# GpSimd makes the low halves of the normalized x from the third tile on, and two weight splits move at the latent joint

## The edit

At each of the three joints the low parts of tiles 0 and 1 stay on VectorE, and those of tiles 2 to 15 go to GpSimd. Before the MLPs GpSimd needs two instructions for a tile (x times the norm weight into a scratch tile, then minus the high part), where VectorE needed one; at the latent joint, which has no norm weight there, it needs one subtraction. At the latent joint VectorE's split of chunk 2 moves behind the last evacuation, that of chunk 3 to between the low parts of tiles 0 and 1; ScalarE's split of chunk 3 moves behind the square root, that of chunk 4 behind the high part of tile 0. The 40 unread matmuls of the first joint get the access pattern of the others; 20 of them had 256 columns and 20 had 264, with other strides, and now all have 264.

```diff
+        xn_full = sb("xn_full", [P, 2, T], F32, h_at + KT * T * 4)
...
+            def block_ramp(base, xn0):
+
+                for j in range(2, KT):
+                    pool.wait_ge(s.xn_hi, xn0 + j + 1)
+                    if j == 2:
+                        pool.wait_ge(s.xn_ready, xn0 + 2)
+                    if base is None:
+                        ins = pool.tensor_tensor(xnl[:, j, :], x[:, j, :], xnh[:, j, :].bitcast(F32), ALU.subtract)
+                    else:
+                        pool.tensor_scalar(xn_full[:, j % 2, :], x[:, j, :], PT[:, base + j:base + j + 1], None,
+                                           ALU.mult).then_inc(s.pool_step, 1)
+                        pool.wait_ge(s.pool_step, (KT - 2) * (xn0 // (2 * KT)) + j - 1)
+                        ins = pool.tensor_tensor(xnl[:, j, :], xn_full[:, j % 2, :], xnh[:, j, :].bitcast(F32),
+                                                 ALU.subtract)
+                    ins.then_inc(s.xn_ready, 1)
...
             squares(0, G_RGO)
+            block_ramp(PT_NORM + 2 * KT, XN_1)
             ffn(0, CS_FFN0, 8)
             squares(1, G_DQ - KT // 2)
+            block_ramp(None, XN_KV)
...
             squares(2, G_MO)
+            block_ramp(PT_NORM + 6 * KT, XN_3)
             ffn(1, CS_FFN1, 32)
...  ScalarE, block_end and block_ramp
-                    for e in range(AHEAD, 4):
+                    for e in range(AHEAD, 3 if b == 1 else 4):
                         split_c(e)
...
-                split_c(4)
+                split_c(3 if base is None else 4)
                 for j in range(KT):
...
                     ins.then_inc(s.xn_hi, 1)
+                    if base is None and j == 0:
+                        split_c(4)
...  VectorE, block_end and block_ramp
-                if split_c:
+                if split_c and b != 1:
                     split_c(2)
                 dve.wait_ge(s.chunk_used, c_last + 1)
                 evac(take(1))
                 if split_c:
-                    split_c(3)
+                    split_c(2 if b == 1 else 3)
                     inverse(n_f, rf)
...
+                def low_or_split(j):
+                    if j < 2:
+                        each(j)
+                    if b == 1 and j == 0:
+                        split_c(3)
                     if j in LO_AFTER:
                         split_c(LO_AFTER[j])
 
-                block_sum(b, base_f, each)
+                block_sum(b, base_f, low_or_split)
...  TensorE, keep_warm
-            def keep_warm(n):
+            def keep_warm():
 
                 for k in range(40):
-                    src = by_two(hh[:, k % KT, :])
-                    if n == 0 and k < 10:
-                        src = hh[:, k % KT, 0:S].rearrange("p (a t) -> p t a", a=2)
-                    elif n == 0 and k < 20:
-                        src = hh[:, k % KT, 0:S].rearrange("p (a t) -> p t a", a=4)
-                    elif n == 0 and k < 30:
-                        src = hh[:, k % KT, 0:T].rearrange("p (a t) -> p t a", a=6)
-                    columns = S if n == 0 and k < 20 else T
-                    pe.matmul(mis[2][:, 0:columns], hh[:, k % KT, 0:P], src, start=True, stop=True)
+                    pe.matmul(mis[2][:, 0:T], hh[:, k % KT, 0:P], by_two(hh[:, k % KT, :]), start=True, stop=True)
```

More of the change, by code:

```diff
@@ L410, in build @@
         s.y_step = sem("y_step")
-        s.spread_set = sem("spread_set")
+        s.pool_step = sem("pool_step")
         s.shifted = sem("shifted")
@@ L797, in _ @@
             squares(2, G_MO)
+            block_ramp(PT_NORM + 6 * KT, XN_3)
             ffn(1, CS_FFN1, 32)
             pool.wait_ge(s.chunk_used, C_FFN1 + FFN_CHUNKS - 32)
-            pool.tensor_copy(x_last[:, :, :], x[:, :, S:T].rearrange("p k b -> p b k")).then_inc(s.spread_set, 1)
+            pool.tensor_copy(x_last[:, :, :], x[:, :, S:T].rearrange("p k b -> p b k")).then_inc(s.pool_step, 1)
             pool.tensor_copy(spread[:, :, :], ident[0:NB, 0:NB].rearrange("p (b a) -> p b a", a=1)
-                             .to_broadcast([NB, NB, KT])).then_inc(s.spread_set, 1)
+                             .to_broadcast([NB, NB, KT])).then_inc(s.pool_step, 1)
             squares(3, G_END - KT // 2)
@@ L2221, in _ @@
             block_sum(N_RGO)
-            keep_warm(0)
+            keep_warm()
             ffn(C_FFN0, G_FFN0, H_FFN0, XN_1, N_X1)
             block_sum(N_F0)
-            keep_warm(1)
+            keep_warm()
             first_pair(C_DQ, G_DQ, XN_KV)
@@ L2542, in _ @@
             block_sum(N_MO)
-            keep_warm(2)
+            keep_warm()
             def turn_tail():
@@ L2587, in _ @@
             pe.wait_ge(s.acc_read, 2 * G_END)
-            pe.wait_ge(s.spread_set, 2)
+            pe.wait_ge(s.pool_step, 2 * (KT - 2) + 2)
             pe.transpose(acc[2][:, 0:P], x_last[:, :, :].rearrange("p b k -> p (b k)"), ident).then_inc(s.x_turned, 1)
```

## The program it belongs to

```python
def rms_norm(x, g):
    y = x * lax.rsqrt(jnp.mean(x * x, axis=-1, keepdims=True) + EPS)
    return y * g
...
    x = x + rms_norm(out, g[1])                                # end of a sub-layer
    f, fb = conv_ffn(rms_norm(x, g[2]), ffn_buf0[l], ...)      # the next one starts from x
    x = x + rms_norm(f, g[3])
    if l == N_A - 1:
        c, kr = shared_kv(x, pos, P['kv_in_g'], P['w_dkv'], P['kv_norm_g'])
```

## Baseline

| what | value |
| --- | --- |
| time, median of 3 runs (lowest to highest) | 2316.05 us (2315.34 to 2317.35) |
| profiled execution: its own time, its span | 2315.39 us, 2313.5 us |
| PE (TensorE matmuls) busy | 2262.2 us, 98% |
| DVE (VectorE) busy | 1572.5 us, 68% |
| ACT (ScalarE) busy | 1097.3 us, 47% |
| POOL (GpSimd) busy | 209.2 us, 9% |
| clock granted to TensorE, mean, share of full | 0.997 |

### One profiled run, no edit

How to read it: one execution, slowest core, us unless ns; L and a number is a source line. 1 busy time by engine, 2 the same in 40 slices (tenths; PEclk the granted TensorE clock), 3 DMA queues, 4 the chain that set the end, 5 groups by cost and what they waited for, 6 DMA issues and landing times.

```text
span 2313.5 us, 53624 instructions
## 1 busy us (share of the span) xinstructions
PE 2262.2 (98%) x20249; PEld 2218.4 (96%) x20249; DVE 1572.5 (68%) x2684; ACT 1097.3 (47%) x1572; POOL 209.2 (9%) x331
## 2 busy tenths in 40 slices
PE   8999999999999999999899999999999999999999
PEld 7998999999999999999888889989999999999999
DVE  6888668775576656775786567587755777567764
ACT  5588445443444434443653445354443444344444
POOL 1320120000000000002123200300000000000011
PEclk9999999999999999999999999999999999999999
DMA  8654655666656665656375733646666666666663
GB/s 252 201 174 147 214 166 164 207 192 199 192 190 187 207 196 182 205 190 198 107 198 162 238 97 119 195 139 204 190 200 194 192 186 203 196 182 207 192 198 98
DMA packets 428989, 425.83 MB, mean 184 GB/s; under 512 B 28569, under 2 KB 416145, under 8 KB 428849
## 3 DMA queue, kind: packets, MB, share of 16 engines
q1 hardware_dynamic: 423456, 415.21, 57.6%
q0 software_dynamic: 5072, 8.93, 1.2%
q10 hardware_dynamic: 352, 0.21, 0.0%
HBM read 420.86 MB, written 3.95 MB: 184 GB/s over the span
## 4 chain that ended last, share of the span: by engine, by line
PE 89%; DVE 6%; ACT 3%; issue 1%; DMA 0%; ACTq 0%; DVEq 0%
PE acc L1997 27%; PE acc L1999 27%; PE acc L1998 27%; DVE lo L1279 2%; PE acc L2350 1%; PE mis L2368 1%; PE mis L2399 1%; DVE x L1595 1%; PE mis L1997 0%; ACT hi L838 0%; PE mis L2455 0%; PE mis L2456 0%; DVE rf L1321 0%; DVE lo_ahead L1290 0%; PE mis L1998 0%
## 5 line engine op out<-in xcount | busy, mean ns | idle before, releaser
L1279 DVE TENSOR_TENSOR lo<-raw,hi 128x1024 fp32r<-128x1024 f32 x724 | 877.0, 1231 | 587.3 <-ACT hi L838 587.0
L838 ACT ACTIVATE hi<-raw 128x1024 fp32r<-128x1024 f32 x724 | 748.5, 1053 | 637.1 <-PE acc L1999 630.6
L1997 PE MATMUL acc<-xnh,hi 128*128 128x264 f32 x3536 | 980.7, 277 | 8.2 <-DVE lo L1279 7.3
L1998 PE MATMUL acc<-xnl,hi 128*128 128x264 f32 x3536 | 977.4, 276 | 0.0
L1999 PE MATMUL acc<-xnh,lo 128*128 128x264 f32 x3536 | 977.4, 276 | 0.0
L1997 PEld LDWEIGHTS acc<-xnh,hi 128*128 128x128 f32 x3536 | 669.8, 189 | 11.8 <-issue 7.3
L1998 PEld LDWEIGHTS acc<-xnl,hi 128*128 128x128 f32 x3536 | 669.8, 189 | 0.3
L1999 PEld LDWEIGHTS acc<-xnh,lo 128*128 128x128 f32 x3536 | 669.8, 189 | 0.0
L1997 PE MATMUL acc<-hh,hi 128*128 128x264 f32 x2048 | 565.6, 276 | 0.0
L1998 PE MATMUL acc<-hl,hi 128*128 128x264 f32 x2048 | 565.2, 276 | 0.0
L1999 PE MATMUL acc<-hh,lo 128*128 128x264 f32 x2048 | 565.2, 276 | 0.0
(11 more groups left out here) (395 smaller groups left out, 2073.2 us busy)
## 6 DMA issues: line engine op xcount, KB each, us to landing
raw<-in_w_ffn_g SPq DMA_DIRECT2D x192, 512.0 KB, 4.7
raw<-in_w_ffn_u SPq DMA_DIRECT2D x192, 512.0 KB, 4.5
raw<-in_w_ffn_d SPq DMA_DIRECT2D x192, 512.0 KB, 4.6
raw<-in_w_rg_in SPq DMA_DIRECT2D x64, 512.0 KB, 5.6
raw<-in_w_rg_o SPq DMA_DIRECT2D x32, 512.0 KB, 4.6
raw<-in_w_mla_o SPq DMA_DIRECT2D x32, 512.0 KB, 4.3
cpage_h<-in_cache_kv_latent SPq DMA_DIRECT2D x48, 256.0 KB, 4.9
raw<-in_w_dq SPq DMA_DIRECT2D x8, 512.0 KB, 3.8
```

The source lines that it names most:

```text
L838: act.activation(high_at(c, e)[:, :, 0:n], raw[:, c % RAW, :, 0:n], ACT.Copy).then_inc(s.hi_ready, 1)
L1279: dve.tensor_tensor(low_at(c, e)[:, :, 0:n], raw[:, c % RAW, :, 0:n], high_at(c, e)[:, :, 0:n].bitcast(F32), ALU.subtract).then_inc(s.lo_r ...
L1997: pe.matmul(out, wh, xh, start=start, stop=False)
L1998: pe.matmul(out, wh, xl, start=False, stop=False)
```

## A guess before measuring

TensorE was taken to bound the kernel, with only its waits at three joints in play: 1.5 us gained at the latent joint, 1.5 lost at each MLP joint, sum +1.5, so 2317.5 us, range 2309 to 2324.

## Timing with the edit

Run time went up by 1.3%.

The changed kernel took 2346.68 us (median of 4, 2345.56 to 2347.54) against 2315.89 us: a ratio of 1.013, 95% interval 1.0118 to 1.0141, some 31 us. The profiled execution's span is 2345.6 us, 32.1 us more than before.

The account below looks back on a forecast made before the run.

Parts of the forecast that it names:

- the size of GpSimd's tile: Before the MLPs: 0.65 us subtraction, 0.5 multiplication, 0.1 gaps, so 1.25 us a tile, about 1.5 with contention.
- the mechanism: Before the MLPs GpSimd becomes the pace and both engines get slower together; 1.5 us lost at each of two joints.
- Its own time: GpSimd's uncontended time for one tile of 264 columns before the MLPs, estimated at 1.25 us.
- The contention: Slowing of GpSimd beside VectorE before the MLPs, taking a tile from 1.25 to about 1.5 us.
- slow case: GpSimd held up throughout, 1.8 us a tile: some 5 us lost at each MLP joint, 2324 us; slower had chance 0.30.
- gave back 1 us a joint: Behind the ramp at each MLP joint, TensorE's wait of about 1 us for a weight split vanishes.
- fast case: GpSimd's tiles keep under 1.35 us, most of 12.4 us of waits goes, near 2308 us; faster had chance 0.24.
- a gain of 1.5 us: Latent joint: sum, root and reciprocal about 2 us earlier, updates of x only about 0.4; 1.5 us gained.

## Afterwards

### Why the prediction was wrong

The prediction was 2317.5 us (2309 to 2324), hardly different, and the kernel took 2346.68.

**Main cause.** At the joints before the two MLPs, the stretches in which x is updated and normalized, GpSimd makes the low parts of 14 tiles (x times the norm weight, less its rounded high part) at 2.58 us each, 36.1 us in all, while TensorE consumes a tile in 1.35 us and has to take them in order. TensorE's waits for low parts there rose from 7.4 to 25.2 us, and the two joints lost 14.6 and 15.0 us. That these low parts are the whole of it was shown by giving them back to VectorE at those two joints alone: 2316.55 us, a ratio of 1.0003 to the kernel before. With one GpSimd instruction a tile instead of two (norm weight left out) the kernel took 2318.09 us: it is the length of GpSimd's work for a tile that counts, not that GpSimd does it.

**The step that failed: the size of GpSimd's tile.** The prediction had the mechanism, GpSimd as the pace and both engines slower together, but put a tile at 0.5 us for the multiplication, 0.65 for the subtraction and 0.1 for gaps, 1.25 in all, and 1.5 with contention, worth 1.5 us lost at each joint. Both terms were too small.
- Its own time: the shortest multiplication is 0.93 us and the shortest subtraction 0.74; back to back a tile takes 1.75 us, in a run in which VectorE's splits and sums were cut to a few columns and VectorE was nearly idle. The estimate halved a two-operand instruction of 528 columns (1.31 us) and took a one-operand instruction to be shorter; it is longer. This alone is above TensorE's 1.35, so even undisturbed GpSimd is the slower partner.
- The contention: 0.25 us a tile assumed, 0.8 found (2.58 less 1.75). With most of VectorE's splits and sums in these ramps left out, the multiplication fell from a mean of 1587 to 1100 ns, the subtraction from 943 to 797, and the kernel from 2346.68 to 2326.59 us. So roughly two thirds of the loss is time in which VectorE's work holds up GpSimd or delays its start, and at most one third GpSimd's own time, since some of VectorE's work stayed in that run. The Trainium skill, GPSIMD Engine Reference, section 8, Key points, says that GpSimd shares its SBUF interfaces with VectorE and contends with VectorE instructions that have two SBUF inputs; the trace agrees (1587 against 1100 ns).

The prediction's slow case was 1.8 us a tile and 2324 us. With 2.58 its own sum, thirteen tiles at 1.23 us over TensorE's pace after a first one 0.8 us late, is some 17 us a joint, near the 14.6 and 15.0 measured: the mechanism held, and its size was wrong. The tile that paces the ramp was the one price with no row of its own kind, neither a TENSOR_SCALAR of this width nor GpSimd beside a busy VectorE for 36 us, and the range should have been wide on the slow side for that reason.

Two smaller steps failed as well. The prediction gave back 1 us a joint because TensorE's wait for a weight split behind the ramp (the 16 tiles) would vanish. It did not: that split stands behind the next reciprocal on VectorE and moves with the ramp. TensorE's wait at the first MLP joint, before and after:

```profile
372.76 0.35 PE L1997 MATMUL acc<-xnh,hi 128*128 128x264 f32 x1 [1.07 <-DVE lo L1279]
388.09 0.35 PE L2025 MATMUL acc<-xnh,hi 128*128 128x264 f32 x1 [1.06 <-DVE lo L1301]
```

And its fast case, near 2308 us if GpSimd's tiles keep under 1.35 us, is not borne out: with the norm weight left out a tile took GpSimd 1.05 us, and TensorE's waits at the MLP joints were still 8.1 us, 7.4 before.

**Latent joint.** Predicted was a gain of 1.5 us, from a weight split that no longer stands before the last evacuation. With GpSimd's low parts and the moved splits there and nothing of GpSimd at the MLP joints, the kernel took 2316.55 us (0.9993 to 1.0013); with the moved splits alone (and the uniform unread matmuls) 2317.08 (0.9991 to 1.0010): no difference that can be measured. The earlier evacuation was rightly seen, 1.7 us at the last square (1120.56 against 1122.24 us), but the ramp gives it back: VectorE has two row splits, of chunks 3 and 4, ahead of the third tile's update, TensorE waits 2.74 us at that tile, and further on VectorE waits for ScalarE's splits as before. In the ramp's last wait nothing of the gain is left (1148.97 against 1148.46 us).

**A reading that misleads.** TensorE's busy time rose by 13.7 us for the same 20,249 matmuls. Behind waits of 3.7 us its granted clock fell (mean 0.76 of full speed from 341 to 348 us at the first MLP joint, 0.58 from 1538 to 1545 us at the second, so partly at 1.2 GHz), and matmuls lasted longer and filled time that would have been waiting. It is not the cause: the two joints lost nearly the same, 14.6 and 15.0 us, at these different clocks, and GpSimd's last low part alone came 17.4 us later at the first (374.12 against 356.70 us).

### What to carry to other kernels

Work moved to an idle engine must be priced for a whole unit, all of its instructions at that engine's own times, and compared with the consumer's pace for that unit (here 1.75 us at best against 1.35); that the idle engine is busy for only 9% of the span says nothing about it. Where the two engines hold each other up, as here (2.58 us a tile, 1.75 with VectorE nearly idle), the price rises just where the move is meant to help, in the stretch in which the engine that gives the work away is busiest, so leave that term wide when no row shows the two side by side. And before moving work off an engine, see what the next wait is: with GpSimd fast enough, at 1.05 us a tile, the kernel was no faster, 2318.09 us, since tiles wait in any case for the updates of x on VectorE (a pair took up to 1.76 us beside GpSimd, 0.89 before) and for the high parts on ScalarE.

### What the runs showed of the hardware

- On GpSimd the one-operand multiplication by a value for each partition took 0.93 us at the least for 128x264, the two-operand subtraction of the same size 0.74. VectorE took 0.41 us for a multiplication of the first form and size and 0.43 for a two-operand instruction of that size. The Trainium skill, GPSIMD Engine Reference, section 4.1, Engine selection, calls one-input work roughly line-rate and two-input work about half of VectorE's speed; for the one-input multiplication the trace does not agree (0.93 against 0.41 us).
- Whether VectorE's second stream comes as TENSOR_TENSOR or as SCALAR_TENSOR_TENSOR made no difference to GpSimd's multiplication (1587 and 1577 ns), although before the change GpSimd's sum of 528 columns took 2.17 us beside the first form and 1.37 beside the second.
- Which engine is held up: in many rows of the first MLP joint the instruction that began second ended as if it had run behind the first. Four GpSimd subtractions (0.74 us undisturbed) that began during a chunk split of VectorE ended 0.59 to 0.61 us after it (352.96 after 352.35), and three pairs of VectorE's updates of x (0.89 us undisturbed) that began during such a subtraction ended 0.92 or 0.93 us after it (356.02 after 355.10). GpSimd's multiplications beside those updates, 1.12 us, do not fit this so simply, so no rule is shown.
- The stretch from the latent joint's last low-part wait to the second MLP joint's sum-of-squares matmuls took 360.3 us in the profile before, 362.1 after, 362.5 with the moved splits alone and 360.0 with the latent joint's low parts on GpSimd as well. The code in it is the same, so 2 us there in a single profile are not read as an effect.
